# RWKV input phase of a hybrid encoder layer: squares of the mixed keys, a later buffer wait, an overlaid buffer, moved gate tiles, even pieces

## The edit

Five edits, all in the two input phases. (1) ScalarE takes the square of kr scaled by k_k from kr itself; L1051, which wrote the product into `kk_b` first, goes, and the kk product at the repeat's end multiplies kr, k_k and the inverse norm in one instruction. (2) VectorE waits for `kk_b_stored` only ahead of the clamps, and the split of the next KR tile moves ahead of that wait. (3) `pack` is allocated first in its phase so that it lies under GLA's v; SP no longer waits for `stored` at the phase's end, ScalarE does so ahead of the first eviction into v (GLA tile 2). (4) The four tiles of the output gate move from the end of GLA to the end of the RWKV phase (tiles 15 to 18); their loads stand ahead of the last store in SP's list, those of the first two GLA tiles behind it. (5) The other tokens are split in two pieces of 416 in two PSUM banks, and one copy reads both.

```diff
-PIECES = ((0, 0, 512), (512, 512, T_OTHER - 512), (T_OTHER, WINDOW_AT, W + HALO))
+HALF_OTHER = T_OTHER // 2
+PIECES = ((0, 0, HALF_OTHER), (HALF_OTHER, BANK, HALF_OTHER), (T_OTHER, WINDOW_AT, W + HALO))
...
-N_LOW, N_RKV, N_GLA_TILES = 3, 12, 12
+N_LOW, N_RKV, N_OUT_GATE, N_GLA_TILES = 3, 12, 4, 8
...
+def other_halves(ap):
+    return ap.rearrange("p (b t) -> p b t", t=HALF_OTHER)
+def other_banks(slot):
+    return slot[:, 0:WINDOW_AT].rearrange("p (b t) -> p b t", t=BANK)[:, :, 0:HALF_OTHER]
...
+            for n in range(N_MIXED, N):
+                weight(n)
+            store(3)
             weight(N)
             weight(N + 1)
-            store(3)
-
-            sp.wait_ge(stored, 64)
...
+            for n in range(N_MIXED, N):
+                begin(n)
+                for k in range(KT):
+                    project(n, k)
             head_sums("rk", 3, 0)
...
-                    nc.scalar.copy(full[:, turn(n), 0:T_OTHER], slot(n)[:, 0:T_OTHER])
+                    nc.scalar.copy(other_halves(full[:, turn(n), 0:T_OTHER]), other_banks(slot(n)))
...
                     act.wait_ge(k_packed, t)
+                    act.wait_ge(kk_packed, t)
...
-                act.wait_ge(kk_raw, t + 1)
+                act.wait_ge(shifted, tile(KR, t) + 1)
...
-                nc.scalar.activation(view(sums), part(KK_COL), ACT.Square).then_inc(squared, 1)
+                nc.scalar.activation(sums, kr, ACT.Square, scale=vecs[:, K_K + t:K_K + t + 1]).then_inc(squared, 1)
...
+            for n in range(N_MIXED, N):
+                high_part(n + 2)
+                act.wait_ge(product, n + 1)
+                nc.scalar.copy(g[:, n - N_MIXED], slot(n)[:, WINDOW_AT:WINDOW_AT + W]).then_inc(copied, 1)
...
-                    dve.wait_ge(kk_b_stored, 16 * t)
                 dve.wait_ge(shifted, tile(KR, t) + 1)
-                nc.vector.tensor_scalar(part(KK_COL), view(kr), vecs[:, K_K + t:K_K + t + 1], None, ALU.mult).then_inc(kk_raw, 1)
...
                 logs(t)
+                low_part(tile(VR, t) + 2)
+                if t:
+                    dve.wait_ge(kk_b_stored, 16 * t)
                 for c in range(2):
...
-                low_part(tile(VR, t) + 2)
...
+                if t == 3:
+                    low_part(N_MIXED + 2)
...
-                tt(part(KK_COL), part(KK_COL), part(B_COL), ALU.mult).then_inc(kk_packed, 1)
+                nc.vector.scalar_tensor_tensor(part(KK_COL), view(kr), vecs[:, K_K + t:K_K + t + 1], part(B_COL), ALU.mult, ALU.mult).then_inc(kk_packed, 1)
...
+            low_part(N_MIXED + 3)
             add_bonus(3)
...
+                if n == V_TILE:
+
+                    act.wait_ge(stored, 64)
```

More of the change, by code:

```diff
@@ L646, in _, with rwkv_in_phase @@
                 add(n)
-def rwkv_in_phase(nc, a, xh, xl, acc, weights, gate_low, place, keep, vecs, kk_b, kk_b_stored, pack_d, extra, gate, bonus, head_ones):
+def rwkv_in_phase(nc, a, xh, xl, acc, weights, gate_low, place, keep, vecs, kk_b, kk_b_stored, stored, pack_d, extra, gate, bonus, head_ones, g):
     with ExitStack() as ctx:
@@ L656, in rwkv_in_phase @@
         SLOTS = 3
+        pack = m.sb("pack", [P, N_CHUNKS, KK_COL])
         w_h, w_l = m.sb("w_h", [P, SLOTS, KT * P], F32R), m.sb("w_l", [P, SLOTS, KT * P], F32R)
         full, own = m.sb("full", [P, 2, TX]), m.sb("own", [P, W + HALO])
-        pack, lora = m.sb("pack", [P, N_CHUNKS, KK_COL]), m.sb("lora", [P, 2, 3 * P])
+        lora = m.sb("lora", [P, 2, 3 * P])
         shifted_by = m.sb("shifted_by", [P, 2, OTHERS, C])
@@ L683, in rwkv_in_phase @@
         pieced, sig_done, gate_done, clamped, bonus_done = sem("pieced"), sem("sig_done"), sem("gate_done"), sem("clamped"), sem("bonus_done")
-        scanned, centred, kk_raw, squared, logged, rooted = (sem(n) for n in ("scanned", "centred", "kk_raw", "squared", "logged", "rooted"))
-        k_factor, k_packed, kk_packed, b_packed, rk_done, stored = (sem(n) for n in ("k_factor", "k_packed", "kk_packed", "b_packed", "rk_done", "stored"))
+        scanned, centred, squared, logged, rooted = (sem(n) for n in ("scanned", "centred", "squared", "logged", "rooted"))
+        k_factor, k_packed, kk_packed, b_packed, rk_done = (sem(n) for n in ("k_factor", "k_packed", "kk_packed", "b_packed", "rk_done"))
         block = ctx.enter_context(nc.Block())
@@ L694, in rwkv_in_phase @@
         tile = lambda what, t: N_LOW + 3 * t + what
-        OWN_TILES = {GD} | {tile(R, t) for t in range(4)}
+        OWN_TILES = {GD} | {tile(R, t) for t in range(4)} | set(range(N_MIXED, N))
         FULL_TILES = [n for n in range(N) if n not in OWN_TILES]
@@ L1162, in empty @@
                 own = slot(n)[:, WINDOW_AT:WINDOW_AT + W]
+                if n == V_TILE:
+                    act.wait_ge(stored, 64)
                 if n < FULL:
                     dst = k[n] if n < V_TILE else v[:, n - V_TILE]
[L1165 removed]
+                    nc.scalar.copy(other_halves(dst[:, 0:T_OTHER]), other_banks(slot(n)))
                     nc.scalar.copy(dst[:, OWN], own).then_inc(emptied, 1)
[L1167 removed]
+                else:
                     nc.scalar.activation(q[:, n - Q_TILE], own, ACT.Copy, scale=GLA_DK ** -0.5).then_inc(emptied, 1)
[L1169 to L1170 removed]
             def softplus(u):
@@ L2612, in build @@
                        xh=xh, xl=xl, ends=ends, resid=resid, starts=lambda engine: [weights.start(engine, n) for n in range(2)])
-            kk_b, kk_b_stored = mp.sb("kk_b", [P, N_CHUNKS, PACK - KK_COL]), mp.sem("kk_b_stored")
+            kk_b, kk_b_stored, stored = mp.sb("kk_b", [P, N_CHUNKS, PACK - KK_COL]), mp.sem("kk_b_stored"), mp.sem("stored")
             gate_low, keep = mp.sb("gate_low", [P, T2]), mp.sb("keep", [P, T])
-            rwkv_in_phase(nc, a, xh, xl, acc, weights, gate_low, place, keep, vecs, kk_b, kk_b_stored, pack_d, extra, gate, bonus, head_ones)
+            rwkv_in_phase(nc, a, xh, xl, acc, weights, gate_low, place, keep, vecs, kk_b, kk_b_stored, stored, pack_d, extra, gate, bonus, head_ones, g)
             v, k_out = mp.sb("v", [P, 4, T]), mp.sb("k_out", [P, 2, T2])
@@ L2768, in lay_out_weights @@
     rkv = [u[:, t * P:(t + 1) * P] for t in range(4) for u in (kr, vr, r)]
-    out["mix_w_in"] = output_tiles(np.concatenate([wdf, wdb, ad, gdf, gdb, pad, gd] + rkv + [k, v, q, gg], 1))
+    out["mix_w_in"] = output_tiles(np.concatenate([wdf, wdb, ad, gdf, gdb, pad, gd] + rkv + [gg, k, v, q], 1))
     up = np.zeros((P, 2 * P), w.dtype)
```

11 lines of the change are left out of this document (6 added, 5 removed).

## The computation

```python
proj = h @ w_in
gla_p, rw_p = proj[..., :GLA_COLS], proj[..., GLA_COLS:]
q, k, v, g, gd_f, gd_b = _split(gla_p, GLA_SPLITS)
...
rw = rw_p + rwkv_mu_prev * (prev - rw_p) + rwkv_mu_next * (nxt - rw_p)
r, kr, vr, wd_f, wd_b, ad, gd = _split(rw, RWKV_SPLITS)
...
a = jax.nn.sigmoid((rwkv_a0 + ad @ rwkv_a_up).astype(f32))
kk = heads(kr * rwkv_k_k, RWKV_HEAD)
kk = kk / jnp.maximum(jnp.sqrt(jnp.sum(jnp.square(kk), axis=-1, keepdims=True)), 1e-12)
k2 = heads(kr * (1.0 + (a - 1.0) * rwkv_k_a), RWKV_HEAD)
```

## The kernel as it stood

| | us |
|---|---|
| median of three runs (1801.94, 1807.47, 1820.41) | 1807.47 |
| profiled execution, own time | 1799.23 |
| its span, slowest core (5) | 1797.4 |
| spans of the other cores | 1761.4 to 1789.1 |
| TensorE busy, share of the span | 1612.1 (90%) |
| VectorE, ScalarE, GpSimd busy | 1002.1, 564.2, 132.5 |
| weight loads of TensorE busy | 1376.6 (77%) |

### One profiled run, no edit

The page is one execution under the profiler, slowest core; times in us unless marked ns, Lnnn a source line. Parts: engine busy times, 40 slices in busy tenths (PEclk is TensorE's granted clock), DMA queues, the critical chain, the costliest instruction groups (busy, mean ns, idle before and its releaser), DMA issues. The chain is left out here.

```text
span 1797.4 us, 29713 instructions; the slowest of 8 cores (1761.4 to 1797.4 us)
## 1 busy us (share of the span) xinstructions
PE 1612.1 (90%) x12527; PEld 1376.6 (77%) x12527; DVE 1002.1 (56%) x1659; ACT 564.2 (31%) x943; POOL 132.5 (7%) x249
## 2 busy tenths in 40 slices
PE   7999999999999999848988589879999977779996
PEld 5888888888888888717766378668889867669996
DVE  5444555545545555595765524356777645367764
ACT  4111121111111111063433224245555353344442
POOL 0000000000000000000000000324334202010000
PEclk9888999999999999968998789999999998889998
DMA  6110111010110100002377731114232042216550
GB/s 190 50 56 35 35 69 38 35 71 35 37 69 36 70 36 13 0 24 70 68 94 91 95 75 49 52 64 153 91 108 73 3 171 112 91 52 226 218 189 18
DMA packets 45016, 137.75 MB, mean 77 GB/s; under 512 B 3410, under 2 KB 20818, under 8 KB 39124
## 3 DMA queue, kind: packets, MB, share of 16 engines
q1 hardware_dynamic: 44884, 135.85, 26.0%
HBM read 124.53 MB, written 11.30 MB: 76 GB/s over the span
## 5 line engine op out<-in xcount | busy, mean ns | idle before, releaser
L278 DVE TENSOR_TENSOR main_acc<-main_acc,ffn_psum 128x512 f32<-128x512 f32 x352 | 240.8, 687 | 324.1 <-PE ffn_psum L198 321.2
L186 PE MATMUL ffn_psum<-x_xh,ffn_wi_h 128*128 128x512 f32 x704 | 223.4, 399 | 13.1 <-DVE x_xl L292 13.1
L186 PE MATMUL ffn_psum<-x_xl,ffn_wi_h 128*128 128x512 f32 x704 | 223.2, 399 | 0.0
L186 PE MATMUL ffn_psum<-x_xh,ffn_wi_l 128*128 128x512 f32 x704 | 222.9, 399 | 0.0
L244 ACT CAST ffn_hid_h<-ffn_hid 128x1024 fp32r<-128x1024 f32 x22 | 23.1, 1048 | 489.0 <-DVE ffn_hid L284 489.0
L186 PEld LDWEIGHTS ffn_psum<-x_xh,ffn_wi_h 128*128 128x128 f32 x704 | 136.8, 195 | 41.5 <-issue 13.1
L186 PEld LDWEIGHTS ffn_psum<-x_xl,ffn_wi_h 128*128 128x128 f32 x704 | 137.0, 195 | 28.5
L186 PEld LDWEIGHTS ffn_psum<-x_xh,ffn_wi_l 128*128 128x128 f32 x704 | 136.9, 194 | 28.4
L198 PE MATMUL ffn_psum<-ffn_hid_h,ffn_wo_h 128*128 128x512 f32 x352 | 140.9, 400 | 4.2 <-DVE ffn_hid_l L286 4.2
L198 PE MATMUL ffn_psum<-ffn_hid_l,ffn_wo_h 128*128 128x512 f32 x352 | 140.6, 399 | 0.0
L198 PE MATMUL ffn_psum<-ffn_hid_h,ffn_wo_l 128*128 128x512 f32 x352 | 140.5, 399 | 0.0
(11 more groups left out here) (434 smaller groups left out, 3228.8 us busy)
## 6 DMA issues: line engine op xcount, KB each, us to landing
ffn_raw_in<-ffn_w_in_dram SPq DMA_DIRECT2D x22, 1024.0 KB, 7.3
x_raw<-mix_w_in_dram SPq DMA_DIRECT2D x27, 512.0 KB, 3.6
main_acc<-ffn_w_in_dram SPq DMA_DIRECT2D x12, 1024.0 KB, 5.3
rws_pack<-pack SPq DMA_DIRECT2D x19, 642.0 KB, 5.3
ffn_raw_out<-ffn_w_out_dram SPq DMA_DIRECT2D x22, 512.0 KB, 5.0
window_second<-ffn_w_in_dram SPq DMA_DIRECT2D x10, 1024.0 KB, 5.2
main_acc<-ca_w_kv_dram SPq DMA_DIRECT2D x16, 512.0 KB, 3.7
pack<-rin_pack SPq DMA_DIRECT2D x4, 1544.0 KB, 22.7
```

The costliest lines, as they stand in the source:

```text
L186: mm = pe.matmul(ps[:, at + c * BANK:at + c * BANK + tn], w[:, f % 2, cols], x[:, k, t0:t0 + tn], start=(k == 0 and j == 0), stop=(k == KT ...
L278: nc.vector.tensor_tensor(acc[:, o, t0:t0 + tn], acc[:, o, t0:t0 + tn], ps[:, at:at + tn], ALU.add).then_inc(added, 1)
```

## Forecast, written ahead of the run

Each repeat was taken as a loop through the landing of stores; 1799.2 - 13.5 (repeats) + 14.3 (phase's end) - 10.5 (GLA) + 0.5 = 1790.0, and with the median 8.3 above the profiled execution 1798.3 us, range 1780 to 1814.

## On the chip

Faster: a run takes 0.76% less time than it did.

Median of 18 runs 1788.5 us, against 1806.4 for the kernel before in the same measurement: ratio 0.9924, 95% interval [0.9895, 0.9953]. On the 1807.47 us of the prediction's base that is 1793.7 us; forecast were 1798.3, in a range of 1780 to 1814. The gain, 0.8% (0.5% to 1.1%), is on the edge of what one measurement tells from none. The time is that of the slowest of 8 cores, and which one that is changed from run to run. Ratios are of runs in which no die stood out by a lower granted clock; where one die did so through most runs of a kernel, the experiments give the mean span of the other, undisturbed die's four cores instead (median over the runs), against the kernel before on the same chip.

The account below looks back on a forecast made before the run.

Parts of the forecast that it names:

- The new wait in the repeats: Repeats: landing of the next K tile's load, behind the stores, holds ScalarE's cast; 9.5 or 10.6 us of work follow.
- Its size: Repeats: stores 1 to 3 come 4.0, 4.8 and 4.7 us earlier, 13.5 us off in sum.
- its landing moves with store 1: Repeats: the load behind store 1 lands earlier by as much as that store; store 2 then gains 4.8 us.
- the lower end of the term: Repeats: two later landings each stretched by 3.6 us, leaving a gain of 6.3 us.
- TensorE's idle in the repeats: Repeats: TensorE still waits some 4 us, at the gate logits and the start of the next K tile.
- The end, 14.3 us given back: Phase's end: GLA's first matmul starts 30.3 us after V's shift, against 16.0 from store issue before; 7.7 to 20.9 possible.
- GLA, 10.5 us off: GLA: without the gate tiles it ends at 1125.5 instead of 1136.0, 10.5 us off.
- Now lie under the 19.9 us that TensorE idles there: RWKV phase's end: TensorE's 19.9 us of idle time covers the moved gate tiles; uncovered they would cost 10.5 us again.
- The sum: Whole kernel: 1799.2 - 13.5 + 14.3 - 10.5 + 0.5 = 1790.0 us profiled, 1798.3 for the median.
- TensorE takes over: Rival, repeats: store issue to load landing 27 us or less (18.5 by the skill), TensorE bounds; 1781.4 us, chance 0.20.
- Slower: Rival, phase's end: loads behind the last stores give back more than is gained, up to 1815.2 us; chance 0.22.
- the break-even: Phase's end: first GLA load landing 36.0 us behind the last pack store cancels the gain; 28.8 with stretched landings.

Follow-up runs that it names:

- gate_again: Second run of the `gate_back` kernel, beside the changed kernel on one chip: ratio 0.9869 to the kernel before, against 0.9951 for the changed kernel.
- wait_back: Changed kernel with VectorE's kk_b wait and the split at their old places, squares still from kr: ratio 1.0058; 1778.4 against 1778.3 us on the undisturbed die.
- gate_back: Changed kernel with the gate tiles back in GLA and GLA's two loads ahead of the last stores: 1748.0 against 1778.3 us before, undisturbed die.
- end_wait: `gate_back` kernel with SP's wait for the last pack store's landing put back at the phase's end: ratio 0.9867.
- loads_first: Changed kernel with GLA's two loads ahead of the last pair of stores: 1748.6 against 1778.3 us for the kernel before, undisturbed die.

## Review

### Why the prediction held, and where it missed

- **The new wait in the repeats**: right. The cast of the next K tile is released by the DMA (16.25 and 11.87 us), the load lands 1.0 us behind kk_b, the head sums show no gap, and `gate_again`'s third repeat, without that cast, is 2.6 to 4.0 us shorter. The work behind the landing came out as forecast too: from the landing of the load to the next pack store, 10.5 us in the repeat where SP waits for the gate copy (forecast 10.6), and 9.6 in the next (forecast 9.5), on nearly every core of the three executions. `wait_back` shows that the source of the squares alone brings nothing; the later wait and the earlier split carry the gain.
- **Its size**: too large. Of 13.5 us the three executions show 9.4, 12.1 and 9.8. The step that failed is "its landing moves with store 1", and the same step for store 3. From a pack store to the landing of the load behind it the kernel before took 30.0, 31.7 and 29.4 us for stores 0 to 2 (means over the cores), the changed kernel 30.6, 33.4 and 31.4, and 30.4 to 33.0 in the other two executions; kk_b, 24.4 us after its issue before, took 25.2 to 26.1. The prediction had this as the lower end of the term, with 2 x 3.6 us. The reason it gave, that with shorter repeats the same bytes come in less time, is not shown: the first two kk_b stores landed 24.9 us after their issue before and 25.9 to 26.5 in the changed kernel, but 22.9 (`gate_back`), 25.2 (`gate_again`) and 28.3 us (`end_wait`) in kernels whose first two repeats are the changed kernel's, so the landing varies more than that from one execution to the next. Why it does stays open. The pack stores of repeats 0 to 2 stand 41 to 43 us apart; forecast were 41.
- **TensorE's idle in the repeats, "some 4 us"**: on core 4 1.1, 9.1 and 4.8, a mean of 5.0: right in the mean, not in each repeat.
- **The end, 14.3 us given back**: right, 14.0 to 14.5. GLA's first matmul comes 28.6 to 29.1 us behind the shift, for 30.3 forecast; the first GLA load lands 24.6 to 25.1 us behind the pack store (means over the cores), for 26.3. That 26.3 was the middle between two rows and no row's own number, so its closeness is partly luck. `loads_first` shows the cause.
- **GLA, 10.5 us off**: 9.3 to 9.7. It ends 1.1 us after the last q eviction (1120.14 + 0.33 to 1120.98 + 0.55). Pieces of 416 cost nothing: GLA takes 96.2 to 96.6 us with 12 tiles, 96.3 before.
- **"Now lie under the 19.9 us that TensorE idles there"**: wrong as a reason. Part of that idle was SP's wait for `stored`, which another edit removes and `end_wait` prices at 9.3 us. Without it TensorE idles 7.87 + 4.91 us there. With the loads early, moving the tiles takes 10.3 us from GLA (96.5 to 86.2) and gives back 7.8 at the end and 1.6 in repeat 3: 0.9 us left, less than the scatter; on the undisturbed die of one chip the kernels with and without the move take 1748.6 and 1748.0 us. As the change orders the loads, edit 4 loses: 240 us by the stretches against 218 to 223 with it undone.
- **The sum**: -9.2 us by the forecast's terms, -4.6 to -7.4 by the stretches, and -13.7 (8.5 to 19.0) and -8.8 (0 to 17.6) by the timed ratios. The stretches are means over cores and rest on one execution of before, the times are of the slowest core; the runs don't explain the rest of the difference. That the time of the first measurement lies below the forecast, though the repeats gained less than forecast, is therefore not to the credit of its terms.
- **TensorE takes over**: no; the nearest is core 3 of the changed kernel. Its stores stand 37.9 and 39.0 us apart; in the first of these repeats the load lands 22.5 us after its issue, 27.4 behind the pack store, at the edge of that rival's 27, and TensorE waits only 0.86 us at the gate logits. But even there ScalarE's cast waits 7.97 us for the DMA, and the next store follows 10.5 us behind the landing. The 18.5 us estimated for that rival from store to landing came in no repeat of the changed kernel; the least was 22.8.
- **Slower**: it didn't occur. GLA's first load landed 26.9 us behind the last pack store on core 4 (1006.83 to 1033.7), where the forecast took 26.3 and the break-even was 36.0.

### What to carry over

In SP's queue a load behind a store was as late as the store, so look for what stands behind the last big transfer of a phase: here two lines in another order were worth 13 us, more than the whole change brought by the same stretches. Before work is moved under an engine's idle time, ask which wait makes that idle time, and whether the same change removes it. A wait that is moved later pays by the work that then runs ahead of it on its engine; freeing only the first consumer moves the stall to the next.

### What was not expected of the hardware

In one execution the two cores of a pair can run at a lower clock where the others don't. Windows of the same stretch, first core 0, then core 4 of the changed kernel; the third column from the end is TensorE's granted clock:

```profile
830.00:865.00 35.00, 35.00 (x190) 29.47 (x189) 28.16 (x58) 17.29 (x25) 0.00 (x0) 1.00 0.15 46
```
```profile
830.00:865.00 35.00, 35.00 (x157) 28.92 (x156) 24.73 (x49) 12.43 (x17) 0.00 (x0) 0.81 0.14 46
```

Core 0 has full speed, the 2.4 GHz level, and core 4 has 0.81, with TensorE busy throughout on both. Read in windows of 5 us, core 4's clock is 0.81 in every one from 805 to 880 us: a steady value between the two levels (1.2 and 2.4 GHz), and not some time at one and some at the other. Ahead of this phase TensorE had stood still 20.96 us on core 0 and 20.95 on core 4. Cores 4 and 5, the two with the lower clock, issue their first pack store at 874.65 and 873.16 us, the others at 861 to 866. In the profiled execution of the kernel before it was cores 2 and 3 (0.81), in `gate_again` 0, 1, 6 and 7, so the change is not its cause, and the slowest core can change from run to run. What chooses the pair was not tried.
